# Expert weights in paired transfers, a new order of down and up weights, and a new split of the first loads

## The diff under test

Three things change, and the placement of buffers with them.

1. The host packs the up weights so that the two units of a pair lie beside each other for each partition, and from expert 10 on a pair is loaded by one transfer of 4 MB (`load_pairs`), when both of its units' buffers are free. TensorE then waits for a pair at k = 0 and 4 and not for a unit at every second k; the expert loop of TensorE is split in two at expert 10.
2. From e = 20 on SyncE loads both units of the down weights of expert e+1 ahead of all up weights of expert e+3.
3. At the turn, other units come in other places of the order, and two more go in halves: the first down unit of expert 0, and unit 0 of expert 2, whose first half is loaded once the first k-step of expert 0 is done (`half_free`). Units 0 and 2 of expert 1 are in halves too, unit 2 of expert 0 no longer.

```diff
-W1_SLOT = [3, 4, 5, 0]
-W2_SLOT = [2, 1]
-ODD_AT = [25736, 13824, 20480, 7168]
-EXTRA_AT = [0, 11264]
+W1_SLOT = [3, 4, 1, 2]
+W2_SLOT = [5, 0]
+ODD_AT = [20480, 24576, 7168, 11264]
+EXTRA_AT = [0, 15360]
+SINGLE = 10
...
+            def pair_of(e, h):
+                return wts[bass.ds((e * E_UNITS + 2 * h) * P, 2 * P), :].rearrange("(p i) c -> p i c", i=2)
...
             def unit_of(e, u):
-                return wts[bass.ds((e * E_UNITS + u) * P, P), :]
+                return pair_of(e, u // 2)[:, u % 2, :] if u < W1_UNITS else wts[bass.ds((e * E_UNITS + u) * P, P), :]
...
                 elif name == "g0":
-                    load_w1(1, 0, True)
+                    load_w1(1, 1, True)
...
-                    load_half(1, 2, 0, True)
+                    load_half(1, 0, 0, True)
                     sp.wait_ge(out_done, KD)
-                    load_half(0, 2, 0, False)
+                    load_w2_half(0)
...
+            def load_pairs(e, t, odd, pairs=range(2)):
+                buf, arrival = (w1_odd_pair, w1_odd_in) if odd else (w1_pair, w1_in)
+                for h in pairs:
+                    if h == 0:
+                        sp.wait_ge(up_used, (t - 2) * (W1_UNITS - 1) + 2)
+                    else:
+                        sp.wait_ge(up_done, t - 1)
+                    sp.dma_start(buf[h].rearrange("p (i c) -> p i c", i=2), pair_of(e, h)).then_inc(arrival[2 * h], 16)
...
             sp.wait_ge(*used["so3"])
+            load_w2(0, 1)
+            sp.wait_ge(out_done, 2 * KD)
+            load_half(1, 0, 1, True)
+            load_extra(1)
+            sp.wait_ge(*used["wout0"])
             load_w1(0, 3, False)
-            sp.wait_ge(out_done, 2 * KD)
-            load_w1(1, 1, True)
-            load_half(1, 2, 1, True)
-            sp.wait_ge(*used["wout0"])
-            load_w2(0, 0)
             sp.wait_ge(*used["wout1"])
-            load_w2(0, 1)
+            load_w1(0, 2, False)
             sp.wait_ge(wout_used, 5)
             load_half(0, 1, 1, False)
             sp.wait_ge(wout_used, 6)
-            load_half(0, 2, 1, False)
+            load_w2_half(1)
             sp.wait_ge(wout_done, 4)
             load_half(0, 1, 0, False)
-            load_extra(1)
+            load_half(1, 2, 0, True)
+            load_w1(1, 3, True)
             sp.wait_ge(xn_ready, 4)
             sp.wait_ge(h1_squared, 4)
-            sp.wait_ge(h1_kept, 1)
-            load_w1(1, 3, True)
-
-            load_up(2, 2, 0)
+            sp.wait_ge(half_free, 1)
+            load_half(1, 2, 1, True)
+
+            sp.wait_ge(half_free, 2)
+            load_half(2, 0, 0, False)
+            sp.wait_ge(up_used, 1)
+            load_half(2, 0, 1, False)
+            load_up(2, 2, 0, range(1, W1_UNITS))
             load_up(3, 3, 1)
...
-            with sp.Fori(1, TURN) as i:
+            with sp.Fori(1, SINGLE // 2 - 2) as i:
                 for odd in (0, 1):
                     e = 2 * i + odd
                     load_up(e + 3, e + 3, 1 - odd)
                     load_down(e + 1, e + 1)
+            load_up(SINGLE - 1, SINGLE - 1, 1)
+            load_down(SINGLE - 3, SINGLE - 3)
+            load_pairs(SINGLE, SINGLE, 0)
+            load_down(SINGLE - 2, SINGLE - 2)
+            with sp.Fori(SINGLE // 2 - 1, TURN) as i:
+                for odd in (0, 1):
+                    e = 2 * i + odd
+                    load_pairs(e + 3, e + 3, 1 - odd)
+                    load_down(e + 1, e + 1)
             for e in range(2 * TURN, E - 3):
                 odd = (e + 1) % 2
-                ahead = 1 if e < E - 4 else 0
-                load_up(e + 3, e + 3, odd, range(ahead))
                 load_down(e + 1, e + 1)
-                load_up(e + 3, e + 3, odd, range(ahead, W1_UNITS))
+                load_pairs(e + 3, e + 3, odd)
...
-                    if k % 2 == 0:
-                        in_halves = k == 4 or k == 2 and not odd
-                        extra_use = in_halves + (1 if later and not odd and k < 4 else 0)
+                    if k % (2 if single else 4) == 0:
+                        in_halves = (k in (0, 4) if odd else k == 2) or k == 0 and not first
+                        extra_use = in_halves + (1 if later and not odd and k == 0 else 0)
                         pe.wait_ge(arrival[k // 2], 16 * (pair + 1 + extra_use))
...
     up = inp["w_mlp1"][0].reshape(E, W1_UNITS, 2, P, 2, 512, 2).transpose(0, 1, 3, 2, 4, 6, 5).reshape(E, W1_UNITS, P, UNIT)
+    up = up.reshape(E, 2, 2, P, UNIT).transpose(0, 1, 3, 2, 4).reshape(E, W1_UNITS, P, UNIT)
```

More of the change, by code:

```diff
@@ L194, in meta_ssd_mla_moe @@
         ztanh = w(R + 9984, 512).rearrange("p (i t) -> p i t", i=2)
-        zcopy = w(R + 10496, 512).rearrange("p (i t) -> p i t", i=2)
+        zcopy = w(28672, 512).rearrange("p (i t) -> p i t", i=2)
         ysq = w(R + 4096, 1024).rearrange("p (i t) -> p i t", i=4)
@@ L214, in meta_ssd_mla_moe @@
         rest = w(20032, 64).rearrange("p (b e) -> p b e", b=2)
-        nf = w(24576, 1024)
+        nf = w(28672, 1024)
         nfin = [ring[:, W1_SLOT[2] * SLOT + n * 512:W1_SLOT[2] * SLOT + (n + 1) * 512] for n in range(2)]
@@ L227, in meta_ssd_mla_moe @@
         scat = w(6656, SEQ)
-        scat_last = w(13312, SEQ)
+        scat_last = w(17408, SEQ)
         actT_last = xgT
@@ L235, in meta_ssd_mla_moe @@
         pww = w(20292, 4)
-        wpad = w(13568, 256).rearrange("p (b t) -> p b t", b=2)
+        wpad = w(17664, 256).rearrange("p (b t) -> p b t", b=2)
         fin = w(3072, 2048).rearrange("p (b d) -> p b d", b=2)
@@ L308, in meta_ssd_mla_moe @@
         wout_done, h1_ready, h1_squared, xn_ready = sem("wout_done"), sem("h1_ready"), sem("h1_squared"), sem("xn_ready")
-        h1_kept = sem("h1_kept")
+        half_free = sem("half_free")
         half_ready, low_gathered, xg_halves, first_trans, xgT_low_ready, root_ready = sem("half_ready"), sem("low_gathered"), sem("xg_halves"), sem("first_trans"), sem("xgT_low_ready"), sem("root_ready")
@@ L365, in meta_ssd_mla_moe @@
         w2_sb = [ring[:, s * SLOT:s * SLOT + UNIT] for s in W2_SLOT]
+        w1_pair = [ring[:, W1_SLOT[u] * SLOT:W1_SLOT[u] * SLOT + 2 * UNIT] for u in (0, 2)]
+        w1_odd_pair = [w(ODD_AT[u], 2 * UNIT) for u in (0, 2)]
         extra = [w(at, UNIT // 2) for at in EXTRA_AT]
@@ L422, in load_w2, with load_w2_half @@
                 sp.dma_start(w2_sb[c], unit_of(e, W1_UNITS + c)).then_inc(w2_in[c], 16)
+            def load_w2_half(h):
+                cols = slice(h * (UNIT // 2), (h + 1) * (UNIT // 2))
+                sp.dma_start(w2_sb[0][:, cols], unit_of(0, W1_UNITS)[:, cols]).then_inc(w2_in[0], 16)
             def load_extra(i):
@@ L538, in _ @@
                 with sp.Fori(1, SEQ // SLOTS) as r:
-                    load_up(0, r * E, 0)
-                    load_up(1, r * E + 1, 1)
+                    load_pairs(0, r * E, 0)
+                    load_pairs(1, r * E + 1, 1)
                     load_down(0, r * E)
@@ L544, in _ @@
                             e = 2 * i + odd
-                            load_up(e + 2, r * E + e + 2, odd)
+                            load_pairs(e + 2, r * E + e + 2, odd)
                             load_down(e + 1, r * E + e + 1)
@@ L1828, in _ @@
             mm(bank[6][:, E:2 * E], tri[:, 0:P], mask[:, 1, :], False, True).then_inc(pos_done, 1)
-            keep_h1(1, 1).then_inc(h1_kept, 1)
+            keep_h1(1, 1).then_inc(half_free, 1)
             def weights_trans():
@@ L1913, in up_bias, with up @@
                            b1all[i * E:(i + 1) * E, j * 512:(j + 1) * 512], start, False)
-            def up(t, pair, odd, between, first=False, later=False):
+            def up(t, pair, odd, between, first=False, later=False, single=False):
                 if first:
@@ L1937, in up @@
                         last.then_inc(up_used, 1)
+                    elif first and k == 0:
+                        last.then_inc(half_free, 1)
                 last.then_inc(up_done, 1)
@@ L1953, in down @@
                     if final and k in (0, 4):
-                        pe.wait_ge(w1_in[k // 4], 16 * (E // 2 + 1 + k // 4))
+                        pe.wait_ge(w1_in[k // 4], 16 * ((SINGLE // 2 + 2) if k else (E // 2 + 2)))
                     elif final and k == 2:
@@ L1963, in down @@
                     elif k == 0:
-                        pe.wait_ge(w2_in[0], 16 if first == 0 else 16 * (t - 1) if later else 16 * t)
+                        pe.wait_ge(w2_in[0], 16 * t if later else 32 if first == 0 else 16 * (t + 1))
                     for j in range(2):
@@ L1977, in expert_round, with step @@
                 t0, pair0 = r * E, r * (E // 2)
-                def step(t, pair, odd, gathers, scatters, routing, first=None):
+                def step(t, pair, odd, gathers, scatters, routing, first=None, single=False):
                     def between(k):
@@ L1996, in step @@
                     up_bias(t + 1)
-                    up(t + 1, pair, odd, between, later=r is not FIRST)
```

(14 more changed lines are left out.)

## The computation

```
u = rms_norm(h, norm_mix) @ w_in          # z, xbc, dt, q_a, kv_a, gates
h = h + (g_ssd * (ssd(...) @ w_ssd_out) + g_mla * (mla(...) @ w_o)) @ w_out
xn = rms_norm(h, norm_ffn)
top_w, top_e = softmax(top_4(xn @ w_router + b_router))
for e in range(32):                       # float32, D = D_EXPERT = 1024
    hb = xn[tokens of e] @ w1[e] + b1[e]  # 1024 x 2048: "up", 8 MB
    ob = clamped_swiglu(hb) @ w2[e] + b2[e]   # 1024 x 1024: "down", 4 MB
    h[tokens of e] += top_w * ob
return rms_norm(h, norm_final)[:, 16:]
```

## The kernel as it stood

| | before |
|---|---|
| median of three runs | 1320.92 us (1320.56 to 1322.09) |
| profiled execution: its own time | 1322.06 us |
| its span in the profile | 1320.3 us |
| TensorE matmuls busy | 1280.0 us (97%) |
| TensorE waits for weights from DMA (up to 1.2 us each) | 21.2 us in 26 waits, after 400 us |
| HBM read | 465.39 MB |
| granted TensorE clock, mean | 0.999 |

### Its profile

The page is one execution under the profiler, slowest core; times in us unless marked ns, Lnnn a source line. Parts: engine busy times, 40 slices in busy tenths (PEclk is TensorE's granted clock), DMA queues, the critical chain, the costliest instruction groups (busy, mean ns, idle before and its releaser), DMA issues.

```text
span 1320.3 us, 18065 instructions
## 1 busy us (share of the span) xinstructions
PE 1280.0 (97%) x7149; PEld 643.4 (49%) x7149; DVE 474.9 (36%) x1121; ACT 342.8 (26%) x681; POOL 60.8 (5%) x73
## 2 busy tenths in 40 slices
PE   9999999999999999999999999999999999999997
PEld 7888878899984333333333233333332333333332
DVE  5969989988653111211112111111121111121112
ACT  4757777754342101111011000100110110111102
POOL 1000024322010000000000000000000000000000
PEclk9999999999999999999999999999999999999999
DMA  8333153555979999999999999999999999999996
GB/s 313 116 129 129 73 214 141 213 192 212 390 276 381 415 412 428 426 429 428 428 428 428 428 428 428 429 428 429 429 429 429 428 428 428 428 428 428 428 428 267
DMA packets 37411, 467.19 MB, mean 354 GB/s; under 512 B 4224, under 2 KB 4256, under 8 KB 8816
## 3 DMA queue, kind: packets, MB, share of 16 engines
q1 hardware_dynamic: 37072, 465.97, 85.0%
q10 hardware_dynamic: 288, 0.52, 0.1%
HBM read 465.39 MB, written 1.08 MB: 353 GB/s over the span
## 4 chain that ended last, share of the span: by engine, by line
PE 41%; DMA 27%; DVE 0%; issue 0%; SPq 0%; ACT 0%; DVEq 0%; ACTq 0%
PE bank L1503 39%; DMA ring<-wts_dram 27%; PE bank L1881 1%; PE bank L1875 1%; PE bank L1905 0%; SPq L422 0%; SPq L530 0%; DVE work L1497 0%; DVE work L1464 0%; ACT work L940 0%; DVE work L1408 0%; DVEq L106 0%; DVE work L1410 0%; ACT work L837 0%; PE bank L1865 0%
## 5 line engine op out<-in xcount | busy, mean ns | idle before, releaser
L1503 PE MATMUL bank<-ring,work 128*64 128x512 f32 (+2 forms) x2152 | 490.1, 588 | 21.9 <-DMA ring<-wts_dram 21.2
L1503 PE MATMUL bank<-work 128*64 128x512 f32 (+8 forms) x2216 | 433.7, 545 | 2.9 <-DVE work L1404 1.0
L1503 PEld LDWEIGHTS bank<-ring,work 128*64 128x64 f32 (+1 forms) x2152 | 156.8, 138 | 306.1 <-issue 261.9
L1503 PEld LDWEIGHTS bank<-work 128*64 128x64 f32 (+4 forms) x2216 | 147.4, 143 | 257.5 <-issue 246.5
L1503 PE MATMUL bank<-hn_hi,split 128*128 128x256 f32 (+1 forms) x896 | 173.3, 288 | 3.7 <-DVE split L1027 3.3
L1431 DVE COPY work<-bank 128x256 f32<-128x256 f32 x30 | 12.7, 425 | 452.3 <-PE bank L1905 452.3
L1503 PEld LDWEIGHTS bank<-hn_hi,split 128*128 128x128 f32 x896 | 141.6, 189 | 6.4 <-issue 4.3
L1503 PE MATMUL bank<-hn_lo,split 128*128 128x256 f32 (+1 forms) x448 | 127.3, 284 | 0.0
L1027 DVE TENSOR_TENSOR split<-ring,split 128x1024 fp32r<-128x1024 f32 x88 | 112.3, 1277 | 27.3 <-ACT split L637 27.0
L1408 DVE TENSOR_SCALAR work<-bank 128x512 f32<-128x512 f32 x32 | 22.1, 692 | 262.3 <-PE bank L1503 262.3
L868 ACT ACTIVATE work<-bank 128x512 f32<-128x512 f32 x31 | 18.5, 597 | 325.5 <-PE bank L1503 325.5
(11 more groups left out here) (304 smaller groups left out, 1000.2 us busy)
## 6 DMA issues: line engine op xcount, KB each, us to landing
ring<-wts_dram SPq DMA_DIRECT2D x123, 2048.0 KB, 23.5
work<-wts_dram SPq DMA_DIRECT2D x63, 2048.0 KB, 25.2
ring<-slabs_dram SPq DMA_DIRECT2D x23, 2048.0 KB, 8.3
ring<-wts_dram SPq DMA_DIRECT2D x7, 1024.0 KB, 17.0
ring<-decay_rows SPq DMA_DIRECT2D x16, 256.0 KB, 3.2
work<-wts_dram SPq DMA_DIRECT2D x4, 1024.0 KB, 12.1
ring<-slabs_dram SPq DMA_DIRECT2D x2, 1152.0 KB, 5.9
work<-x_dram SPq DMA_DIRECT2D x3, 512.0 KB, 11.2
```

Of the source, the lines that this page charges most:

```text
L1503: return pe.matmul(o, lhsT, rhs, start=start, stop=stop)
```

## Measured

About level: a run takes 0.21% more time than it did.

| | before | after |
|---|---|---|
| median (ten runs each) | 1322.03 us (1320.56 to 1322.62) | 1324.66 us (1323.98 to 1326.04) |
| ratio | | 1.0021, 95% interval 1.0013 to 1.0029 |
| profiled execution: its own time, span | 1322.06, 1320.3 us | 1324.07, 1322.3 us |
| TensorE waits for weights from DMA | 21.2 us in 26 waits, up to 1.2 us | 20.9 us in 25 waits, up to 1.9 us |
| DMA packets, of them under 512 B | 37411, 4224 | 31365, 3552 |

The kernel is slower by 0.21%, about 2.6 us, and lies outside the range given. The forecast started from the median of three runs, 1320.92 us; with ten runs the kernel before is at 1322.03 us.

What follows compares the result with a forecast made beforehand. The weights' DMA queue was taken to set the end of the expert stage. Terms of -0.5 (turn), -2.3 (pairs) and +0.8 us (expert 20) summed to -2.0 us, giving 1318.9 us, range 1314.5 to 1322.0.

Steps and rivals of the forecast that it cites:

- third term of the forecast's sum: At expert 20, down weights first leave one 2 MB transfer queued during half a down matmul (3.7 us): +0.8 us, once.
- The rival that was named for slower: Last nine experts: the shortage recurs in each at 0.8 us, no gain from pairing, about 1327 us; slower had chance 0.10.
- The pairs' gain: Expert stage: pairing replaces 88 transfers by 44, saving at most 3.4 us over 22 experts; counted as -2.3 us.
- The turn: At the turn, the 385 to 390 us gap grows about 2.4 us, those behind close about as much; 1.4 us shortage after: -0.5 us.

## Afterwards

### Why the prediction was wrong

**The main cause.** The kernel became slower because loading both down units ahead of all up weights, from expert 20 on, leaves the weight queue short of work at expert 20 (3.2 us of transfer are missing between 1018 and 1024 us), and the weights set the end. Put into the kernel before, alone, this order cost 3.45 us (1325.58 against 1322.13 us, ratio 1.0024, 1.0015 to 1.0034), with the same hole in the queue; with the up weights of the last experts back in 2 MB units, the changed kernel took 1323.81 us with the down weights first and 1321.74 us with one unit ahead of them. With one pair of up weights put back ahead of the down weights the hole was gone and the changed kernel took 1322.48 us, ratio 1.0001 (0.9992 to 1.0010) to the kernel before.

**The step that failed** is the third term of the forecast's sum. The sum was -0.5 us for the turn, -2.3 for the pairs and +0.8, once, for a shortage at expert 20. The mechanism of that third term was named and its place was right: while one 2 MB unit is queued, the next waits for half a down matmul. Its size was too small. The forecast gives no working for the 0.8 us; with the 4.9 us that a 2 MB unit takes and the 3.7 us of the half matmul, it leaves 0.8 + 4.9 - 3.7 = 2.0 us for all delays between them. In the trace there are two delays. TensorE hears of a unit only after its data has moved: the queue thins from 1018 us on (213 GB/s until 1020 us, where 431 is its rate), while its last unit is seen to land at 1021.5 us. And the transfer issued at 1020.41 us brings the rate back only during 1022 to 1024 us (115 GB/s in the 2 us before, 270 in these). The hole measured 3.2 us, so the two delays taken together are 3.2 + 4.9 - 3.7 = 4.4 us. A second, smaller dip followed one expert later, 0.8 us of transfer (377 and 319 GB/s from 1050 to 1054 us). Together, 400 instead of 428 GB/s from 1000 to 1060 us is 3.9 us. With 3.9 in place of 0.8 the sum comes to +1.1 us, where the medians moved by 2.6. The 1.5 us between are not explained; the gains that the other two terms count were not clearly seen at the end, as told below. The forecast's base, the median of three runs at 1320.92 us, was also 1.1 us under that of ten, within the spread of the runs (1320.56 to 1322.62).

The Trainium skill, "DMA: Bandwidth & Descriptors", section on the anatomy of one DMA, written for transfers issued by GpSimd where here SyncE issues, gives a transfer a fixed cost of about 2.0 us, most of it between the last byte and the semaphore. The trace agrees in kind, with some 2 to 3 us from the thinning of the queue to the landing. It shows a second delay beside it, some 2 us behind the issue.

**The rival that was named for slower**, a shortage of 0.8 us recurring in all nine last experts, gave about 1327 us (nine times 0.8 on the base is 1328.1, or 1327.6 with the turn's 0.5 off). It did not occur: the dip at 1050 us is the last one in which the queue stayed short. After the hole, SyncE issues 12 MB within some 6 us, 29 us of transfer, and TensorE takes 27.4 us for an expert where it waits for nothing, so the queue lengthens by nearly 2 us per expert.

**The pairs' gain** was a little over the forecast where it could be seen. While TensorE waits for the queue, one expert takes 29.21 us with pairs (from the start of the DMA leg at 704.12 us to that at 996.25, ten experts) and 29.37 us without (703.99 to 997.65): 0.15 us per expert, where 2.3 us on 22 experts is 0.10. (The kernels measured afterwards repeat it, 29.22 us with pairs and 29.38 without.) By 1021.6 us the changed kernel was 1.6 us ahead of the one before, although its profiled execution had been 0.8 us behind at 299 us, 0.6 of it before 80 us, ahead of every changed transfer. From there to the end it took 300.7 us against 297.1: the 3.6 us lost outweigh what was gained. Nor does the gain show where the hole is closed by putting a whole pair ahead (1322.48 us): TensorE then waits 4.0 us, five times between 1186 and 1245 us, for the down weights behind 4 MB. With 2 MB units and the old order put back in the tail, pairs remaining for experts 10 to 22, the kernel took 1321.74 us, ratio 0.9995 (0.9986 to 1.0004): whether 1 to 2 us of the gain reach the end is not settled.

**The turn**, forecast at -0.5 us, shows no gain that stands clear of the spread. The gap at 385 to 390 us grew (279 to 151 GB/s) and those at 410 to 440 us closed (369, 410 and 385 to 420, 437 and 426 GB/s), as forecast. But TensorE, 0.84 us behind at 299 us, was 0.83 us behind at the first expert's long run of matmuls (409.89 against 409.06 us). The weight queue's first repeating leg started at 704.0 and 703.2 us in two kernels with the old turn, and from 703.0 to 704.1 us in five with the new one. The turn was not run by itself.

**Left open.** If the 0.83 us before the change's transfers are set down to chance, the profiled executions put 3.6 - 1.6 - 0.83 = 1.2 us on the change, and the medians put 2.6. The rest, within the spread of runs (the ten of the changed kernel span 2 us), has no cause shown. Whole pairs in the last experts made TensorE wait 1.85 and 1.76 us at a time; with 2 MB units there, in the same order, the kernel took 1323.81 us, which is not surely less than the changed kernel's 1324.66. All ten runs of the changed kernel also show a mean granted TensorE clock of 0.996 or 0.997, the kernel before 0.998 or 0.999; the last section follows a drop of the clock in the profiled execution, where it was not on the path that set the end. What it costs in the others is not shown.

### What to carry to other kernels

Where a transfer queue sets the end, give each order of issue its horizon: what is queued behind a transfer must last through the delay until that transfer is seen to land, the work that then frees a buffer, and the start of the next transfer. Here the two delays came to 4.4 us beside 3.7 us of matmul, and one 2 MB unit of 4.9 us was too little. A transfer that waits for the buffer freed last should not stand in program order ahead of all those whose buffers are free. Too much ahead of it delays it in turn: with 4 MB ahead TensorE waited 4.0 us for the down weights. And a busy engine hides the loss: look for it in the queue's GB/s over short windows, not only in the engine's waits.

### What the runs showed of the hardware

Packets grew with what one transfer brings to a partition: the weights' packets were 16 KB each with 2 MB units (8369 large packets for 137.1 MB) and 24 KB on average with pairs (5614 for 137.8 MB), and 0.5% more rate came with them (431 against 429 GB/s between 680 and 1000 us). Packet size and number of transfers changed together, so which of the two gave it is not known.

A wait of 1.76 us in the changed kernel was followed by a lower granted clock. The wait, then windows around it:

```profile
1249.29 5.24 PE L1534 MATMUL bank<-ring,work 128*64 128x512 f32 x16 [1.76 <-DMA ring<-wts_dram]
```

```profile
1218.00:1247.00 29.00, 27.15 (x134) 9.24 (x130) 4.49 (x12) 2.75 (x5) 0.00 (x0) 1.00 1.00 429
1247.50:1249.30 1.80, 0.04 (x6) 0.05 (x2) 0.00 (x0) 0.00 (x0) 0.00 (x0) 0.95 1.06 455
1249.30:1252.60 3.30, 3.30 (x8) 1.07 (x10) 0.00 (x0) 0.00 (x0) 0.00 (x0) 0.51 0.97 417
1252.60:1275.00 22.40, 22.40 (x106) 7.67 (x104) 3.88 (x9) 2.31 (x4) 0.00 (x0) 1.00 1.00 429
```

TensorE stood idle for 1.76 us before 1249.3 us, then ran about 3.3 us at the lower of its levels (0.51 of full, 1.2 GHz), and 16 matmuls took 5.24 us where others of that kind take 3.65. The wait of 1.85 us one expert earlier was followed by no such drop, nor was one of 2.33 us in the kernel with one pair put ahead at expert 20 only. The 1.6 us were not on the path that set the end: the chain of waits runs past them through the pair issued at 1246.92 us, which landed at 1278.34 us and which TensorE awaited; without the drop TensorE would by this chain have stood there the longer, which was not run.
